# q and k kept column by column, with score products that read a row pair at a step of 16 tokens

## What was changed

qT and kT keep the order in which the tokens arrive, so the normalized q and k are stored without reordering. The score products pick the 128 tokens of a row pair out of that order, with a step of 16 elements (32 bytes) between tokens, both for the keys (the weights of the product) and for the queries (the moving operand). The keys of the last two row pairs, which come from the halo, are read as before. Nothing else differs.

```diff
         hT_rp = hT_own.rearrange("p k (c r) -> p k c r", r=16)
+
+        qT_rp = qT.rearrange("p k (c r) -> p k c r", r=16)
+        kT_rp = kT[:, :, 0:2048].rearrange("p k (c r) -> p k c r", r=16)
...
                 for jj in range(5):
-                    ins = e.matmul(S_ps[j % 2][:, jj * 128:(jj + 1) * 128],
-                                   lhsT=kT[pr, h // 2, (c0 + jj) * 128:(c0 + jj + 1) * 128],
-                                   rhs=qT[pr, h // 2, lp * 128:(lp + 1) * 128], start=True, stop=True)
+                    b = c0 + jj
+                    keys = kT_rp[pr, h // 2, :, b] if b < 16 else kT[pr, h // 2, b * 128:(b + 1) * 128]
+                    ins = e.matmul(S_ps[j % 2][:, jj * 128:(jj + 1) * 128], lhsT=keys,
+                                   rhs=qT_rp[pr, h // 2, :, lp], start=True, stop=True)
                 ins.then_inc(s_S, 1)
...
                     if Sx == 8:
                         dst = kT[:, idx[1], 2048:2304]
                     else:
-                        dst = (qT if isq else kT)[:, idx[1], 0:2048].rearrange(
-                            "p (r c) -> p c r", c=128)[:, Sx * 32:(Sx + 1) * 32, :]
-                        z_v = z_v.rearrange("p (c r) -> p c r", r=16)
-                        r_v = r_v.rearrange("p (c r) -> p c r", r=16)
+                        dst = (qT if isq else kT)[:, idx[1], Sx * 512:(Sx + 1) * 512]
```

## What the kernel has to compute

```python
h = _rmsnorm(x, norm1_w[l]) * (1.0 + scale1) + shift1
z = h @ w_in[l] + b_in[l]
q, k, v, u, g_a, g_b = jnp.split(z, split_pts, axis=-1)
q = _rmsnorm(q.reshape(b, s, N_NA_HEADS, HEAD_DIM), q_norm_w[l])
k = _rmsnorm(k.reshape(b, s, N_NA_HEADS, HEAD_DIM), k_norm_w[l])
v = v.reshape(b, s, N_NA_HEADS, HEAD_DIM)
y_na = _neighbourhood_attention(q, k, v, rpb[l]) @ w_na_out[l]
# in the attention, for each row of the grid, over a window of 8 rows and 16 columns:
scores = jnp.einsum('bqhd,biqjhd->bhqij', q_r, k_g).astype(jnp.float32) * scale
p = jax.nn.softmax(scores + bias)
out = jnp.einsum('bhqij,biqjhd->bqhd', p, v_g)
```

## Where the time went without the edit

| what | value |
|---|---|
| median of 3 runs | 1377.32 us (1376.59 to 1408.4) |
| profiled execution, its own time | 1378.48 us |
| its span on the slowest core | 1376.9 us |
| spans of the 8 cores | 1363.3 to 1376.9 us |
| TensorE busy, share of the span | 1078.8 us, 78% |
| VectorE busy | 628.8 us, 46% |
| ScalarE busy | 415.7 us, 30% |
| granted TensorE clock, 100 to 200 us / 430 to 560 us / 700 to 760 us | 0.74 / 0.50 / 1.00 |

### One profiled run, no edit

One profiled execution on the slowest core, in us unless ns is written; L12 is line 12 of the kernel. 1 busy time (PEld: TensorE's weight loads), 2 busy tenths in 40 slices (PEclk: granted clock), 3 DMA queues, 4 the chain that ended last, 5 costly groups with the idle time before them and its releaser, 6 DMA issues.

```text
span 1376.9 us, 17534 instructions; the slowest of 8 cores (1363.3 to 1376.9 us)
## 1 busy us (share of the span) xinstructions
PE 1078.8 (78%) x6052; PEld 537.0 (39%) x6052; DVE 628.8 (46%) x825; ACT 415.7 (30%) x651; POOL 126.5 (9%) x175
## 2 busy tenths in 40 slices
PE   0065657574791588887199999998999999999999
PEld 0032223131350365665044444443444444444444
DVE  0156675766571366567122222564444444444444
ACT  0245454554303445555122222223112111211120
POOL 2000000000001000001012223244011011000000
PEclk9997768686796555556699999999999999999999
DMA  9911212020038723325910001922532021200113
GB/s 134 189 63 49 74 34 89 31 92 31 1 98 173 147 35 62 63 63 81 197 29 0 0 1 30 216 61 26 97 62 53 9 49 23 53 1 1 62 62 123
DMA packets 49157, 91.70 MB, mean 67 GB/s; under 512 B 5680, under 2 KB 22448, under 8 KB 48432
## 3 DMA queue, kind: packets, MB, share of 16 engines
q0 software_dynamic: 27824, 47.06, 21.4%
q1 hardware_dynamic: 21248, 43.52, 10.1%
HBM read 123.99 MB, written 12.58 MB: 99 GB/s over the span
## 4 chain that ended last, share of the span: by engine, by line
PE 69%; DMA 9%; issue 8%; ACT 6%; DVE 6%; POOL 0%; SPq 0%; DVEq 0%; ACTq 0%; POOLq 0%
PE ps_all L553 16%; PE ps_all L573 16%; PE ps_all L413 5%; PE ps_all L536 4%; PE ps_all L503 4%; PE ps_all L506 4%; PE ps_all L378 4%; PE ps_all L437 3%; PE ps_all L388 3%; DMA arena<-btab 3%; DMA arena<-x 2%; PE ps_all L374 2%; DMA arena<-w_fn 2%; PE ps_all L512 2%; PE ps_all L509 2%
## 5 line engine op out<-in xcount | busy, mean ns | idle before, releaser
L553 PE MATMUL ps_all<-arena 128*128 128x512 bf16 x1024 | 225.2, 381 | 2.5 <-DVE arena L877 1.3
L573 PE MATMUL ps_all<-arena 128*128 128x512 bf16 x1024 | 223.5, 379 | 0.0
L677 ACT ACTIVATE arena<-ps_all 128x512 f32<-128x512 f32 x128 | 76.4, 597 | 345.9 <-PE ps_all L553 344.2
L889 DVE SCALAR_TENSOR_TENSOR arena<-ps_all,arena 128x512 bf16<-128x512 f32 x128 | 88.4, 692 | 137.0 <-ACT arena L677 137.0
L553 PEld LDWEIGHTS ps_all<-arena 128*128 128x128 bf16 x1024 | 100.4, 98 | 125.4 <-issue 6.0
L905 DVE SCALAR_TENSOR_TENSOR arena<-ps_all,arena 128x512 f32<-128x512 f32 x128 | 96.1, 751 | 116.0 <-PE ps_all L573 116.0
L573 PEld LDWEIGHTS ps_all<-arena 128*128 128x128 bf16 x1024 | 100.2, 98 | 120.8
L413 PE MATMUL ps_all<-arena 64*128 64x128 bf16 x640 | 90.2, 304 | 43.3 <-ACT arena L631 41.8
L631 ACT ACTIVATE arena<-ps_all 128x640 bf16<-128x640 f32 x128 | 90.0, 704 | 84.4 <-PE ps_all L413 70.2
L791 DVE TENSOR_TENSOR arena<-arena 128x640 bf16<-128x640 bf16 x128 | 64.4, 512 | 105.5 <-ACT arena L631 103.9
L777 DVE SCALAR_TENSOR_TENSOR arena<-arena 128x512 bf16<-128x512 f32 (+1 forms) x36 | 81.0, 2294 | 55.9 <-ACT arena L617 55.9
(11 more groups left out here) (103 smaller groups left out, 1125.8 us busy)
## 6 DMA issues: line engine op xcount, KB each, us to landing
arena<-x SPq DMA_DIRECT2D x34, 512.0 KB, 3.4
arena<-w POOLq DMA_DIRECT2D x64, 256.0 KB, 9.3
arena<-w_ada POOLq DMA_DIRECT2D x12, 1024.0 KB, 9.2
arena<-w_in POOLq DMA_DIRECT2D x16, 512.0 KB, 22.9
arena<-xT SPq DMA_DIRECT2D x32, 256.0 KB, 17.7
out<-arena SPq DMA_DIRECT2D x32, 256.0 KB, 2.0
fscr<-arena SPq DMA_DIRECT2D x64, 64.0 KB, 2.0
arena<-fscr SPq DMA_DIRECT2D x4, 1024.0 KB, 19.7
```

What stands on the lines that cost most here:

```text
L553: ins = e.matmul(bank(f % 4), lhsT=W1q[qt % 2][:, kc, fc * 128:(fc + 1) * 128], rhs=h2T[:, kc, tb * 512:(tb + 1) * 512], start=(kc == 0), ...
L573: ins = e.matmul(bank(4 + n % 4), lhsT=W2q[qt % 2][:, fc, oc * 128:(oc + 1) * 128], rhs=aTq[i % 2][:, fc, :], start=(fc == 0), stop=(fc == 7))
L889: e.scalar_tensor_tensor(out=aTq[i % 2][:, fc, :], in0=bank(f % 4), scalar=0.0, in1=sqf[f % 2], op0=ALU.is_gt, op1=ALU.mult).then_inc(s_aT, 1)
```

## Timing with the edit

New time over old: 1.0192, so slower.

The changed kernel took 1404.13 us in the median against 1376.95 us before, a ratio of 1.0192 with a 95% interval of 1.0166 to 1.0218: it became slower by about 27 us. The ratio is taken from the fast executions alone; each of the two medians has one slow one in it (1505.27 and 1408.4 us). The profiled execution of the changed kernel took 1401.31 us, with a span of 1399.8 us on its slowest core.

What follows compares the result with a forecast made beforehand. A loop between VectorE and ScalarE was taken to bound the projection's own blocks, and TensorE the attention. From 1377 us, 45 us gained and 22 us added gave 1354 us, range 1315 to 1395 us.

Steps and rivals of the forecast that it cites:

- 45 us gained in the projection: Projection's own blocks: cheaper stores of q and k, 58 us in all, of which 45 us was counted.
- 22 us lost in the attention: Attention score products: exposed loads of weights at a step, 30 to 60 us, counted as 22 us after stalls and clock.
- The step that failed: Attention score products: queries read at a step of 16 had no price row and were counted as none.
- the 58 us written down: Projection: 32 stores falling from 2.520 us to about 0.692 us, 1.83 us each, 58 us in all.
- 13 us off: Projection's own blocks: 58 us cut to 45 us, as TensorE at the lower clock would be the next limit in part.
- The hope of a better clock: Attention: a busier TensorE might run at a better clock, one reason to count only 22 us; no size of its own.
- The strongest way to the other side: Attention: both operands at a step slow 640 score products by 0.13 us, 83 us, ending at 1415 us; over 2% slower: 0.15.

## Review

### Why the prediction was wrong

The forecast was 1354 us, faster by 23 us, from 45 us gained in the projection and 22 us lost in the attention. The measured time was 1404.13 us, slower by 27 us.

**The main cause.** Reading the queries, the moving operand of the score products, at a step of 32 bytes made, together with the keys at the same step, each product 0.134 us dearer: five took 1.32 us in place of 0.65 us, and the attention 283.1 us in place of 217.3 us. With the queries alone at a step the attention took 275.1 us and the kernel was 2.6% slower than before; with the keys alone at a step it took 222.1 us and the kernel was 1.4% faster.

**The step that failed** was "No row prices a moving operand at such a step; at the lower clock there is time for it, so I count none." A missing row was turned into a price of zero. The reasoning was that a slower TensorE leaves the memory more time per column. It leaves some, but not enough: with the queries alone at a step, one product followed the other after 0.23 us, at the lower clock as at the upper one, where a contiguous product takes TensorE 0.11 us at the lower clock (the section on the hardware has the rows). So the lower clock hid less than half of that time. What was left out was worth 57.8 us of the attention; with it the sum would have come to about 1412 us.

**The gain was sized nearly right, but not for the reason given.** The stores fell from 2.520 us to 0.750 us, 32 times 1.77 us, 57 us, against the 58 us written down; 41.6 us of it reached the start of the attention, against the 45 us that were counted. With plain stores and contiguous reads the kernel took 0.971 of the time before, so the gain also reached the end. The forecast took 13 us off because TensorE would be the next limit in part of these blocks. The traces put the missing 15 us elsewhere. Each cycle of two blocks, one of the core's own and one of the other half, has eight stores, and the last two start behind the VectorE work (L734 before, L738 after) that releases TensorE's products for the other half's block, so next to nothing waits for them. One cycle before and then after, from the own block's products of u to the next cycle's (timeline rows of TensorE and VectorE):

```profile
220.85 3.57 PE L378 MATMUL ps_all<-arena 128*128 128x512 bf16 x8 [5.05 <-DVE arena L734]
...
271.44 1.23 DVE L734 TENSOR_TENSOR arena<-arena 128x1024 bf16<-128x1024 f32 x1
...
272.58 4.78 DVE L777 SCALAR_TENSOR_TENSOR arena<-arena 128x512 bf16<-128x512 f32 x2
272.92 7.74 PE L378 MATMUL ps_all<-arena 128*128 128x512 bf16 x24 [1.09 <-DVE arena L734]
...
292.54 3.57 PE L378 MATMUL ps_all<-arena 128*128 128x512 bf16 x8 [5.12 <-DVE arena L734]
```

```profile
200.02 3.57 PE L381 MATMUL ps_all<-arena 128*128 128x512 bf16 x8 [4.05 <-DVE arena L738]
...
237.02 0.58 PE L400 MATMUL ps_all<-arena 128*128 128x512 bf16 x1 [2.98 <-ACT arena L610]
...
240.82 1.22 DVE L738 TENSOR_TENSOR arena<-arena 128x1024 bf16<-128x1024 f32 x1
...
241.96 0.74 DVE L778 SCALAR_TENSOR_TENSOR arena<-arena 128x512 bf16<-128x512 f32 x1
242.30 7.32 PE L381 MATMUL ps_all<-arena 128*128 128x512 bf16 x24 [1.10 <-DVE arena L738]
...
261.51 3.57 PE L381 MATMUL ps_all<-arena 128*128 128x512 bf16 x8 [4.82 <-DVE arena L738]
```

Up to the other half's block it took 52.1 us before (220.85 to 272.92) and 42.3 us after (200.02 to 242.30): 9.8 us less, with six stores that fell by 10.6 us together. From there to the next cycle it took 19.6 us and 19.2 us. Two stores of every eight are 14 us of the 57 us. TensorE did not become the limit of the own blocks: after the change it still waits there for ScalarE (2.98 us in the row at 237.02).

**The keys were priced too high.** The 22 us stood for a weight load that 128 columns do not cover, by the 47 ns that a load at a step took longer in the v projection. With the keys alone at a step, five products took 0.69 us against 0.65 us, 0.01 us each, and the attention 4.8 us more. The weight load's record grew from 131 to 159 ns, and at the clock of 0.50 nearly all of that was hidden even behind 128 columns.

**The hope of a better clock failed** in the attention. The forecast had lowered its cost because a busier TensorE might run faster there. The granted clock stayed at 0.50, the lower level of 1.2 GHz, from 421 to 659 us, as it had been before the change. In the projection it did come: over the cycle of two blocks shown above the granted clock was 0.74 before and 0.83 after.

**The strongest way to the other side was what happened.** It said that reading both operands at a step slows each score product by 0.13 us, 83 us in all, and ends at 1415 us; the price was 0.134 us. No row stood behind the 0.13 us, so that the two are so close is luck. The time ended lower, since the added work first filled stalls: TensorE's idle time ahead of the products with v fell from 29.7 to 10.7 us. So the forecast saw this way and still counted it at nothing in its sum.

### What to carry to other kernels

Moving a reordering from a store to a read does not make it free: price the read on the operand that would do it, and where no row has that price, carry it as a range, never as zero. For products of 128 columns as here, read the moving operand so that each 16 bytes give at least two of its elements (that cost 0.01 us a product at the lower clock, but 0.05 us at the upper one), or put the step on the weights, whose longer load was hidden here: keeping only k column by column took 0.986 of the time before. A gain on an engine that sets the pace in one stage and a loss on the engine that sets it in another are not weighed by busy time, but each in its own stage.

### What the runs showed of the hardware that was not expected

A product whose queries are read at a step of 8 or 16 takes nearly the same time at both levels of TensorE's clock. Every kernel here issues its first ten score products, those of two heads, at the upper clock, and the others at the lower one, as the windows of the changed kernel show (us of the stretch, busy us of PE, PEld, DVE, ACT and POOL, then the granted clock, DMA share and GB/s):

```profile
376.80:378.50 1.70, 1.60 (x10) 0.85 (x10) 0.00 (x0) 0.00 (x0) 1.70 (x5) 1.00 0.08 7
421.00:659.00 238.00, 228.03 (x1578) 129.41 (x1576) 107.37 (x201) 88.71 (x126) 7.09 (x9) 0.50 0.23 38
```

The first ten on the timeline: contiguous (the kernel before), then the queries at a step of 4, of 8 and of 16 with contiguous keys, and last the changed kernel, with both at a step of 16:

```profile
418.36 0.51 PE L413 MATMUL ps_all<-arena 64*128 64x128 bf16 x10 [1.49 <-DVE arena L752]
375.99 0.84 PE L419 MATMUL ps_all<-arena 64*128 64x128 bf16 x10 [1.49 <-DVE arena L757]
377.26 1.51 PE L419 MATMUL ps_all<-arena 64*128 64x128 bf16 x10 [1.49 <-DVE arena L757]
396.67 1.53 PE L418 MATMUL ps_all<-arena 64*128 64x128 bf16 x10 [1.49 <-DVE arena L756]
376.77 1.63 PE L418 MATMUL ps_all<-arena 64*128 64x128 bf16 x10 [1.49 <-DVE arena L756]
```

The two heads lie on different halves of the partitions, and their products run side by side: in the changed kernel the single records of one head start at 376.77, 377.00, 377.24, 377.48 and 377.71 us, those of the other at 377.01, 377.27, 377.51, 377.75 and 377.99 us. So the distance between two products of one head is 0.24 us, already for the first, which runs alone, and later, at the lower clock, it is 0.24 us as well. The same distances in every kernel (the mean of the first ten's, the median of the later ones; the eight cores of a run agree within 0.01 us):

| queries | at the clock of 1.00, us | at the clock of 0.50, us |
|---|---|---|
| contiguous | 0.06 | 0.11 |
| step of 4 (8 bytes) | 0.11 | 0.12 |
| step of 8 (16 bytes) | 0.22 | 0.23 |
| step of 16 (32 bytes) | 0.23 | 0.23 |
| step of 16, keys too | 0.24 | 0.24 |

Contiguous products go with TensorE's clock. At a step of 8 or 16 elements 128 queries lie in 128 pieces of 16 bytes, at a step of 4 in 64 pieces; the time follows the pieces, about 1.7 ns for each (an estimate from 0.22 us / 128 and 0.11 us / 64), at either clock. At the lower clock TensorE's own 0.11 us covers 64 pieces, which is why a step of 4 looks free there, and it covers half of 128. Which part of the chip sets this time, no run here shows. No run tried a step of 2, or the two heads side by side through the whole attention.

The windows hold another surprise: the granted clock of the attention was 0.50 throughout 238 us in which the records have TensorE busy for 228 us.
